# Dilated attention in four 64x64 tiles with compact groups, sums spread by one transpose, one gate product, and later weight splits in the mixed stage

## The edit

The dilated layer's groups are taken in the order dilation 4, dilation 16, dilation 1. For the first two, a query block of 64 tokens meets only its own 64 keys, so that a unit has 256 + 2 x 64 score columns instead of 256 + 2 x 128; scores are computed in tiles of 64 x 64 (two halves of the queries, two heads), the values of these two groups are kept by halves so that one contraction of 128 covers both, and the mask shrinks with them. In both attention layers GpSimd spreads the two reciprocal sums of a unit over a 128x128 tile, and one transpose brings it to PSUM ahead of the values. The two gates become one product with 36 stationary columns (4, a gap of 28, 4), with the gap zeroed by GpSimd. The norm's scale is spread by a transpose of the broadcast column instead of a product of ones with a diagonal. In the mixed stage the weight splits come one or two steps later, and the squares and scalings of the mLSTM's last two heads come behind the output gate's exponentials; the denominators of the mLSTM have two buffers.

```diff
+GROUP_AT = (1, 2, 0)
+HP = P // 2
...
             def attention_weights(half, hf, w, groups):
-                for g in range(groups):
+                for at_, g in enumerate(GROUP_AT if groups == NG else range(groups)):
                     for kind in range(3):
-                        load_cols(half, 0, (g * 3 + kind) * 4, w, hf * 512 + (kind * groups + g) * D)
+                        load_cols(half, 0, (at_ * 3 + kind) * 4, w, hf * 512 + (kind * groups + g) * D)
...
-                    own = slice(qt * P, (qt + 1) * P)
-                    yield dict(k=hf * 4 + pr, qt=qt, W=512, mask=mask[:, qt, :], residues=True,
-                               scores=[(0, 256, pr, slice(0, S)), (256, 128, 4 + pr, own), (384, 128, 8 + pr, own)],
-                               values=[(0, pr * P), (1, pr * P), (qt, 512 + pr * P), (qt, 1024 + pr * P)])
+                    yield dict(k=hf * 4 + pr, qt=qt, W=S + P, mask=mask[:, qt, :], residues=True,
+                               scores=[(0, S, 8 + pr, slice(0, S))], own=(pr, 4 + pr),
+                               values=[(0, pr * P), (1, pr * P), None], at=pr * P)
...
-        MIX_SPLIT = tuple(u for q in range(8) for u, tiles in enumerate(MIX_TILES) if 2 * q + 1 in tiles)
+        MIX_SPLIT = (2, 3, 5, 7, 9, 10, 12)
...
             def spread_scale(name):
-                pe.wait_ge(s["diag"], at(stg, "diag", 1))
+                pe.wait_ge(s["rstd"], at(stg, "rstd", 2))
...
-                    last = pe.matmul(ps[:, b, t * P:(t + 1) * P], const("ones"), diag[:, t, :], start=True, stop=True)
+                    last = pe.transpose(ps[:, b, t * P:(t + 1) * P],
+                                        stat("rstd", 2)[:, t:t + 1].broadcast_to([P, P]), ident)
...
-                for j, (c, W, g, keys) in enumerate(un["scores"]):
-                    for h in range(2):
-                        r = slice(h * HD, (h + 1) * HD)
-                        last = pe.matmul(ps[:, banks[h], c:c + W], qT[r, g, un["qt"] * P:(un["qt"] + 1) * P],
-                                         kT[r, g, keys], start=True, stop=True)
-                        if j == len(un["scores"]) - 1:
-                            last.then_inc(full[banks[h]], 1)
+                for c, W, g, keys in un["scores"]:
+                    for half in range(2 if un["own"] else 1):
+                        M = HP if un["own"] else P
+                        q0 = half * HP
+                        for h in range(2):
+                            r = slice(h * HD, (h + 1) * HD)
+                            last = pe.matmul(ps[q0:q0 + M, banks[h], c:c + W],
+                                             qT[r, g, un["qt"] * P + q0:un["qt"] * P + q0 + M],
+                                             kT[r, g, keys], start=True, stop=True)
+                            if not un["own"]:
+                                last.then_inc(full[banks[h]], 1)
+                for j, g in enumerate(un["own"]):
+                    for half in range(2):
+                        own = slice(un["qt"] * P + half * HP, un["qt"] * P + (half + 1) * HP)
+                        for h in range(2):
+                            r = slice(h * HD, (h + 1) * HD)
+                            last = pe.matmul(ps[half * HP:(half + 1) * HP, banks[h], S + j * HP:S + (j + 1) * HP],
+                                             qT[r, g, own], kT[r, g, own], start=True, stop=True)
+                            if (j, half) == (1, 1):
+                                last.then_inc(full[banks[h]], 1)
...
+                        pe.wait_ge(s["rdb"], at(stg, "rdb", v + 1))
+                        pe.transpose(ps[:, b, S + qt * P:S + (qt + 1) * P], rden_wide[:, v % 3, :], ident)
...
-                        for m, (t, c) in enumerate(values):
-                            for h in range(2):
-                                pe.matmul(ps[h * HD:(h + 1) * HD, b, qt * P:(qt + 1) * P],
-                                          vv[:, t, c + h * HD:c + (h + 1) * HD],
-                                          turned_ring[v % 2][:, h, m * P:(m + 1) * P],
-                                          start=(m == 0), stop=(m == len(values) - 1))
-                        pe.wait_ge(s["rd"], at(stg, "rd", v + 1))
-                        for h in range(2):
-                            last = pe.matmul(ps[h * HD:(h + 1) * HD, b, S + qt * P:S + (qt + 1) * P],
-                                             stat(f"rden{v % 3}", 2)[:, h:h + 1].broadcast_to([P, HD]), ident,
-                                             start=True, stop=True)
+                        for m, tile in enumerate(values):
+                            for half in range(1 if tile else 2):
+                                for h in range(2):
+                                    q, W = (0, P) if tile else (half * HP, HP)
+                                    c = (tile[1] if tile else units[v]["at"]) + h * HD
+                                    val = vv[:, tile[0], c:c + HD] if tile else v_own(units[v]["qt"], half)[:, c:c + HD]
+                                    last = pe.matmul(ps[h * HD:(h + 1) * HD, b, qt * P + q:qt * P + q + W], val,
+                                              turned_ring[v % 2][:, h, m * P + q:m * P + q + W],
+                                              start=(m == 0), stop=(m == len(values) - 1 and q + W == P))
...
-            for gi in range(2):
-                o = ps[0:4, 7, gi * S:(gi + 1) * S]
-                for k in range(KT):
-                    gh, gl = (g_[:, k * 8 + 4 * gi:k * 8 + 4 * gi + 4] for g_ in (gt_hi, gt_lo))
-                    pe.matmul(o, gh, aT_hi[:, k, :], start=(k == 0), stop=False)
-                    pe.matmul(o, gh, aT_lo[:, k, :], start=False, stop=False)
-                    last = pe.matmul(o, gl, aT_hi[:, k, :], start=False, stop=(k == KT - 1))
+            o = ps[0:36, 7, 0:S]
+            for k in range(KT):
+                gh, gl = (g_[:, k * 64:k * 64 + 36] for g_ in (gt_hi, gt_lo))
+                pe.matmul(o, gh, aT_hi[:, k, :], start=(k == 0), stop=False)
+                pe.matmul(o, gh, aT_lo[:, k, :], start=False, stop=False)
+                last = pe.matmul(o, gl, aT_hi[:, k, :], start=False, stop=(k == KT - 1))
...
                 g = u - HEAD_STEP - 4
-                if 0 <= g < NH1:
+                if 0 <= g < 2:
                     head_squares(g)
...
             sigmoid(0)
             half_turned(range(2, 4))
-            head_squares(NH1 - 1)
+            head_squares(2)
+            head_squares(3)
             sigmoid(1)
...
+                def evac_own(name, t, j):
+
+                    b = bank(S_, name)
+                    act.wait_ge(*is_full(S_, name))
+                    for half in range(2):
+                        r = slice(half * HP, (half + 1) * HP)
+                        last = act.activation(v_own(t, half)[j * HP:(j + 1) * HP, :], ps[r, b, :], ACT.Copy,
+                                              scale=stat("rtok", 2)[r, t:t + 1])
+                    last.then_inc(drained[b], 1)
...
+            pool.memset(gt_hi.bitcast(F32), 0.0)
+            pool.memset(gt_lo.bitcast(F32), 0.0).then_inc(s["zeroed"], 1)
...
+            def wide_parts(stg, units):
+
+                n = len(units)
+                for v in range(n):
+                    pool.wait_ge(s["rd"], at(stg, "rd", v + 1))
+                    pool.tensor_copy(rden_wide[:, v % 3, :].rearrange("p (h d) -> p h d", h=2),
+                                     stat(f"rden{v % 3}", 2).unsqueeze(2).broadcast_to([P, 2, HD]))\
+                        .then_inc(s["rdb"], 1)
...
-            def diagonal(stg):
-
-                dve.wait_ge(s["rstd"], at(stg, "rstd", 2))
-                for t in range(TOK):
-                    last = dve.tensor_scalar(diag[:, t, :], ident, stat("rstd", 2)[:, t:t + 1], None, ALU.mult)
-                last.then_inc(s["diag"], 1)
...
-                if 0 <= g < NH1:
+                if 0 <= g < 2:
                     head_scale(g)
...
-            head_scale(NH1 - 1)
+            head_scale(2)
+            head_scale(3)
             gate_heads(0)
```

More of the change, by code:

```diff
@@ L78, in constant_tables, with allowed @@
     c["pick"] = pick
-    c["ones"] = np.ones((P, P))
-    mask_a = np.zeros((P, TOK, 512))
+    mask_a = np.zeros((P, TOK, S + P))
+    def allowed(g, tq, ks):
+        window, dil = DILS[g]
+        return np.where((tq >= ks) & (tq - ks <= window) & ((tq - ks) % dil == 0), 0.0, BIG)
     for qt in range(TOK):
[L82 to L88, removed]
+        mask_a[:, qt, 0:S] = allowed(0, token_at[qt * P:(qt + 1) * P][:, None], token_at[None, :])
+        for half in range(2):
+            own = token_at[qt * P + half * HP:qt * P + (half + 1) * HP]
+            for j, g in enumerate((1, 2)):
+                mask_a[half * HP:(half + 1) * HP, qt, S + j * HP:S + (j + 1) * HP] = \
+                    allowed(g, own[:, None], own[None, :])
     c["mask_a"] = mask_a
@@ L226, in attention_uses @@
     return out
```

(68 more changed lines are left out.)

## The computation

```python
SEQ, D_MODEL = 256, 1024
N_HEADS, HEAD_DIM = 16, 64
DILATED_PAIRS = ((128, 1), (512, 4), (2048, 16))   # (window, dilation)

def first_block(x, ...):
    proj = rmsnorm(x, norm_mix_pre) @ w_in
    dq, dk, dvv, mq, mk, mv, mo, mi, mf = split(proj)     # mi, mf: 4 columns each
    i_pre = mi + b_igate
    logf = log_sigmoid(mf + b_fgate)
    ...                       # diff_attention; mlstm_chunkwise; rmsnorm of heads
    o_mlstm = hm * sigmoid(mo)
    x = x + rmsnorm(concat([o_diff, o_mlstm]) @ w_out)
    x = x + rmsnorm(square(relu(rmsnorm(x) @ w_up)) @ w_down)

def mixer_dilated(h, w_qkv, q_gain, k_gain, w_o, cos, sin):
    qkv = (h @ w_qkv).reshape(B, S, 3, N_DIL, N_HEADS, HEAD_DIM)
    q = rope(rmsnorm(qkv[:, :, 0], q_gain)); k = rope(rmsnorm(qkv[:, :, 1], k_gain))
    # group g: query t sees keys t, t-dil, ..., t-window; the three groups are
    # merged by their maxima and sums, that is, one softmax over all three
    ...
    return attn @ w_o
```

## The kernel as it stood

| | before |
|---|---|
| median of 3 runs | 1122.9 us (1122.76 to 1125.13) |
| the profiled execution | 1122.51 us, span 1120.7 us |
| TensorE busy | 1105.3 us (99%), 7020 instructions |
| VectorE busy | 783.0 us (70%) |
| ScalarE busy | 641.5 us (57%) |
| GpSimd busy | 12.7 us (1%) |
| granted TensorE clock | 1.00 |
| chain that ended last | TensorE 91%, VectorE 4%, ScalarE 4%, issue 1% |

### Profiler output for the unedited kernel

One profiled execution on the slowest core, in us unless ns is written; L12 is line 12 of the kernel. 1 busy time (PEld: TensorE's weight loads), 2 busy tenths in 40 slices (PEclk: granted clock), 3 DMA queues, 4 the chain that ended last, 5 costly groups with the idle time before them and its releaser, 6 DMA issues.

```text
span 1120.7 us, 19084 instructions
## 1 busy us (share of the span) xinstructions
PE 1105.3 (99%) x7020; PEld 965.0 (86%) x7020; DVE 783.0 (70%) x1413; ACT 641.5 (57%) x1104; POOL 12.7 (1%) x21
## 2 busy tenths in 40 slices
PE   9999999999999999999999999999999999999998
PEld 7877898999878888888888999999887779999997
DVE  5886665555567667567765878778875747877876
ACT  5375655444465556555564655555656656655554
POOL 0000000000000000000000000000000000000000
PEclk9999999999999999999999999999999999999999
DMA  9552446665646563255523565655552524665562
GB/s 324 166 167 77 134 131 211 192 186 184 186 130 203 169 195 106 78 187 187 157 70 113 171 206 170 203 189 165 192 183 69 181 95 142 196 207 187 167 202 100
DMA packets 117038, 184.35 MB, mean 164 GB/s; under 512 B 6640, under 2 KB 70384, under 8 KB 116720
## 3 DMA queue, kind: packets, MB, share of 16 engines
q1 hardware_dynamic: 116688, 183.23, 51.6%
q10 hardware_dynamic: 288, 0.29, 0.1%
HBM read 182.45 MB, written 1.05 MB: 164 GB/s over the span
## 4 chain that ended last, share of the span: by engine, by line
PE 91%; DVE 4%; ACT 4%; issue 1%; DMA 0%; SPq 0%; DVEq 0%; ACTq 0%
PE ps L687 10%; PE ps L663 10%; PE ps L689 10%; PE ps L688 10%; PE ps L665 10%; PE ps L664 10%; PE ps L747 5%; PE ps L746 5%; PE ps L748 5%; PE ps L823 2%; PE ps L805 2%; PE ps L840 2%; PE ps L866 1%; DVE w_lo L1717 1%; PE ps L710 1%
## 5 line engine op out<-in xcount | busy, mean ns | idle before, releaser
L1717 DVE TENSOR_TENSOR w_lo<-w_stage,w_hi 128x1024 fp32r<-128x1024 f32 x336 | 403.5, 1221 | 180.6 <-ACT w_hi L1161 179.9
L1161 ACT ACTIVATE w_hi<-w_stage 128x1024 fp32r<-128x1024 f32 x336 | 349.7, 1055 | 196.2 <-PE ps L665 99.6
L687 PE MATMUL ps<-aT_hi,w_hi 128*128 128x256 f32 x992 | 281.5, 284 | 1.2 <-DVE aT_lo L1731 1.1
L689 PE MATMUL ps<-aT_hi,w_lo 128*128 128x256 f32 x992 | 280.7, 283 | 0.0
L688 PE MATMUL ps<-aT_lo,w_hi 128*128 128x256 f32 x992 | 280.7, 283 | 0.0
L663 PE MATMUL ps<-w_hi,aT_hi 128*128 128x512 f32 x480 | 192.2, 400 | 5.0 <-ACT sqb L1423 1.8
L687 PEld LDWEIGHTS ps<-aT_hi,w_hi 128*128 128x128 f32 x992 | 190.2, 192 | 2.8 <-issue 1.3
L688 PEld LDWEIGHTS ps<-aT_lo,w_hi 128*128 128x128 f32 x992 | 190.3, 192 | 1.0
L689 PEld LDWEIGHTS ps<-aT_hi,w_lo 128*128 128x128 f32 x992 | 190.3, 192 | 0.0
L665 PE MATMUL ps<-w_hi,aT_lo 128*128 128x512 f32 x480 | 187.4, 390 | 0.0
L664 PE MATMUL ps<-w_lo,aT_hi 128*128 128x512 f32 x480 | 187.0, 390 | 0.0
(11 more groups left out here) (235 smaller groups left out, 1156.6 us busy)
## 6 DMA issues: line engine op xcount, KB each, us to landing
w_stage<-in_ffn_w_up SPq DMA_DIRECT2D x88, 512.0 KB, 4.7
w_stage<-in_a_w_qkv SPq DMA_DIRECT2D x72, 512.0 KB, 3.8
w_stage<-in_ffn_w_down SPq DMA_DIRECT2D x44, 512.0 KB, 3.5
w_stage<-in_w_up SPq DMA_DIRECT2D x32, 512.0 KB, 3.8
w_stage<-in_w_down SPq DMA_DIRECT2D x32, 512.0 KB, 4.2
w_stage<-in_w_in SPq DMA_DIRECT2D x24, 512.0 KB, 4.6
w_stage<-in_b_w_qkv SPq DMA_DIRECT2D x24, 512.0 KB, 4.5
w_stage<-in_w_out SPq DMA_DIRECT2D x8, 512.0 KB, 3.6
```

The lines of the kernel that those rows point to most:

```text
L687: pe.matmul(o, wh, aT_hi[:, k, :], start=(k == 0), stop=False)
L689: last = pe.matmul(o, wl, aT_hi[:, k, :], start=False, stop=(k == KT - 1))
L1161: act.activation(w_hi[:, slot, :], w_in[:, slot, :], ACT.Copy).then_inc(hi_done[slot], 1)
L1717: dve.tensor_tensor(w_lo[:, slot, :], w_in[:, slot, :], w_hi[:, slot, :].bitcast(F32), ALU.subtract).then_inc(lo_done[slot], 1)
```

## Forecast, written ahead of the run

TensorE was taken to bound the dilated attention. Savings of 9.3 us there, 1 us in the moba layer, 2.8 us at the gates and 1 us in the mixed stage gave 1122.9 - 14.1 = 1109 us, range 1102 to 1118.

## Timing with the edit

New time over old: 0.9833, so faster.

The kernel takes 1104.59 us (median of 4 runs, 1104.38 to 1104.74) against 1123.21 us before on the same chip (median of 4). The ratio is 0.9833, with a 95% interval of 0.9821 to 0.9844: 18.6 us less, inside the forecast range, where 14.1 us less had been forecast.

The account below looks back on a forecast made before the run.

Parts of the forecast that it names:

- the first step of the prediction: Dilated attention: TensorE itself is the limit, one unit following the next every 3.34 to 3.35 us, so TensorE savings leave the time.
- One side step: Dilated attention: VectorE and ScalarE also get a quarter less to do, so they stay behind TensorE.
- The four terms of the unit: Dilated attention, less per unit: transposes 0.25 us, spread of sums 0.09, values 0.12, scores 0.12; together 0.58, over sixteen units 9.3.
- values: Dilated attention: eight of sixteen instructions stream 64 columns instead of 128; 0.12 us off 1.02, half of what columns alone give.
- scores: Dilated attention, the doubtful term: with four tiles side by side, wide 0.64 us again, narrow 0.22 to 0.44; 0.12 us less.
- The prediction's way to a slower kernel: Dilated attention: four tiles pass only two at a time, scores 1.7 to 2.2 us a unit, plus GpSimd wait; 1126 us.
- The other half of that way: Dilated attention: the new wait for GpSimd's copy adds to the dearer scores; together half a microsecond lost per unit.
- the gates: Gate product on TensorE's path: 24 instead of 48 instructions at 0.115 to 0.12 us, 2.8 us less.
- the two other terms of 1 us: Moba layer's spread of the sums, 1 us less, and the mixed stage's weight splits, 1 us less.
- the moba layer: Its sixteen units save only the spread, 0.09 us each, some of it under other waits: 1 us.
- the dropped diagonal: Norm's scale: dropping the diagonal is worth little, since TensorE has other work; no size given.
- the mixed stage: Two weight splits of 2.27 us together stand in the chain; one goes later, the tail may give some back: 1 us.

## Review

### Why the forecast held, and which terms were off

The main cause of the 18.6 us is TensorE's shorter unit in the dilated attention: it fell from 3.34 to 2.55 us, and the two halves of that layer gained 6.16 us each, 12.3 of the 18.1 us by which the profiled span shrank. That TensorE paces the unit was the first step of the prediction, and a run bears it out: with an additional copy per unit on VectorE and on ScalarE, ScalarE was busy 95% of the time, the unit stayed at 2.56 us, and the kernel took 1105.1 us against 1104.59, not measurably more. One side step missed: the prediction gave VectorE and ScalarE a quarter less to do. Over the same four units VectorE's work fell by 22%, but ScalarE's by only 13%: its exponentials went from 0.71 to 0.61 us and its copy from 0.60 to 0.49, and the 0.19 us of reading out each sum did not shrink. So ScalarE's share rose from 68% to 77%; it stayed behind TensorE all the same.

The four terms of the unit, forecast and measured: transposes 0.25 and 0.21 us less; the spread of the sums 0.09 and 0.11; values 0.12 and 0.20; scores 0.12 and 0.26. Together 0.58 were forecast and 0.78 came. The mechanism was right; the scores and the values were mis-sized. The prediction left open whether four 64x64 tiles stream side by side; if they did, it put the narrow scores at 0.22 to 0.44 us, took about the middle, and gave the wide ones their old 0.64 us. They do: the sixteen narrow instructions took 0.23 us, its lower bound, and the wide ones 0.59. For the values it took half of what the columns alone would give (0.255 us); 0.20 us came.

The prediction's way to a slower kernel had four tiles passing only two at a time. With the same products ordered so that only two tiles stand together, the scores cost 1.31 us a unit instead of 0.82 and the kernel took 1111.52 us: more than the 1.08 us of the scores before, but less than the 1.7 to 2.2 us that the prediction had put there without a working. (Its sum there is off too: half a microsecond on sixteen units less the gates' 2.8 us makes 1128 us, and its 1126 comes out only if the two other terms of 1 us are taken off as well.) So without the order of the tiles the compact groups would make the scores dearer, and the change would still win by the transposes, the values and the rest. The other half of that way, a wait for GpSimd's copy, is not there: with the sums spread by products as before, the kernel took 1106.61 us, 2.0 us more, and a unit 0.11 us more.

In the moba layer 1 us was forecast and 0.85 us came, all of it by the spread: with the products back its halves lasted 49.99 and 44.59 us, as before the change (49.98 and 44.58), against 49.60 and 44.11.

At the gates 2.8 us were forecast, from 0.115 to 0.12 us an instruction where the distance before was 0.114; the product went from 5.46 to 2.79 us, 2.67 us less. The spread of the norm's scale ahead of it fell from 0.44 to 0.22 us, and the first dense product began 0.4 us later in the profiled execution, so that 2.53 us show at the end of the stretch. That the dropped diagonal is worth little fits the kernel before, where TensorE never sat idle for it, but no run puts it back; the shorter spread in its place was a small term that the sum did not have.

For the mixed stage the prediction had 1 us, by the weight splits alone. With the splits put back, two of them returned to the chain for 2.27 us, the first part of the stage took 1.0 us more and the tail 0.3 us less: 0.7 us net, so this term was fair. What the prediction lacked is another term for the tail. The order of the mLSTM's last two heads and the output gate's exponentials was left out, and it is worth more than the splits: with the old order the kernel took 1106.36 us, 1.8 us more. TensorE then sat idle for 1.7 us, waiting for the exponentials that empty the output product's banks, as it did for 1.8 us before the change; in the changed kernel this wait is gone. In the profiled execution with the old order its clock also fell to 1.2 GHz behind the gap, but the two executions at a mean clock of 1.000 were still 1.4 and 1.7 us slower than the changed kernel. With the splits' 0.7 us that makes 2.1 to 2.4 us, and the whole stage gained 2.2 us (68.15 to 65.97 us from the turn of the keys to the end of the output product, both at 2.4 GHz).

A little of the 18.6 us may be the clock. On two other chips ten of fourteen executions of the kernel before had a mean granted clock of 0.997 or 0.998 and took 1123.43 to 1124.94 us; the four at 0.999 or 1.000 took 1122.60 to 1122.84. The changed kernel's four were all at 1.000. By these the clock's part is some 0.4 us, an estimate (1123.21 less 1122.8); the two profiled spans, both at 1.000, differ by 18.1 us.

### What to carry to other kernels

Where small products share TensorE, put those of different tiles next to each other: with the same instructions, order alone moved the scores from 1.31 to 0.82 us a unit. Keeping one tile form through a run of them looks worth trying too: with the wide scores in 64x128 tiles the narrow ones behind them rose from 0.23 to 0.39 us, though no run shows that the change of form is the cause. Price a change on a TensorE-bound stretch by the distances in the chain of waits, and look at what the next engine's share becomes: ScalarE went from 68% to 77% over the same four units though its rows got shorter, so the next gain here has to relieve it as well. In a tail where TensorE runs out of work, ask first which evacuation frees the banks of the next product.

### What the runs showed of the hardware

Sixteen 64x64 instructions of 64 columns pass in 0.23 us, 14 ns each, if fours of different tiles stand together; with only two together eight of them took 0.23 us, 29 ns each. Behind products in the 64x128 form the same sixteen took 0.39 us. And a gap in TensorE's work ahead of the first block's output product, with the old order of the mLSTM's heads, left it busy for 1.24 and 0.70 of two stretches of 2 us and was followed by 1.2 GHz and products of 0.43 instead of 0.23 us. The kernel before, busy for 1.14 and 1.02 of 2 us at 108 to 112, kept 2.4 GHz in its profiled execution:

```profile
108.00:110.00 2.00, 1.14 (x9) 0.76 (x8) 1.86 (x9) 0.80 (x5) 0.00 (x0) 1.00 0.66 243
110.00:112.00 2.00, 1.02 (x5) 0.87 (x6) 0.16 (x1) 1.97 (x7) 0.00 (x0) 1.00 0.01 4
```
